# Weight remainders and norm additions moved from VectorE to GpSimd between the stages of a two-block layer stack

## The diff under test

The remainder of the fourth tile in both `half_out` passages, and of the third and fourth tile in both `ffn` passages, goes to GpSimd. In `ffn` ScalarE rounds the fourth tile behind the first slab, and TensorE multiplies the first two slabs with three tiles before it takes the fourth. Six of the seven additions of squares at the end of `ffn` go to GpSimd.

```diff
@@ class Opening @@
-    def gather(self, dve, square, first=1, last=KD):
+    def gather(self, eng, square, first=1, last=KD):
         k = self.k
         for m in range(first, last):
-            dve.wait_ge(self.squared, m + 1)
+            eng.wait_ge(self.squared, m + 1)
             if m > 1:
-                dve.wait_ge(self.gathered, m - 1)
-            k.nc.vector.tensor_tensor(k.rn[:, :], square(0) if m == 1 else k.rn[:, :], square(m), ALU.add).then_inc(self.gathered, 1)
+                eng.wait_ge(self.gathered, m - 1)
+            eng.tensor_tensor(k.rn[:, :], square(0) if m == 1 else k.rn[:, :], square(m), ALU.add).then_inc(self.gathered, 1)
@@ half_out @@
+        @block.gpsimd
+        def _(pool):
+            k.split_low(pool, 3, KD + 3, other=True)
+
...
-            for s in range(2, 4):
-                k.split_low(dve, s, KD + s)
+            k.split_low(dve, 2, KD + 2)
@@ ffn, tensor @@
-            op.project(pe, [(range(KD - 2), range(4))])
+            op.project(pe, [(range(2), range(3)), (range(2), (3,)), (range(2, KD - 2), range(4))])
@@ ffn, scalar @@
-            for s in range(2, 4):
-                k.split_high(act, s, kt.pairs)
+            k.split_high(act, 2, kt.pairs)
             ch = Chain(act, ln_done)
...
                 op.high(act, 0, c.start, c.stop)
+            k.split_high(act, 3, kt.pairs)
             op.square(act, 0, mx[:, 0, :])
@@ ffn, vector @@
-            for s in range(2, 4):
-                k.split_low(dve, s, KF + s - 2)
...
-            op.gather(dve, lambda m: mx[:, m, :])
+            op.gather(dve, lambda m: mx[:, m, :], KD - 1)
@@ ffn, gpsimd @@
+            for s in range(2, 4):
+                k.split_low(pool, s, KF + s - 2, other=s == 2)
+            op.gather(pool, lambda m: mx[:, m, :], 1, KD - 1)
```

## The program it belongs to

```python
def rms_norm(x, gain):
    xf = x.astype(jnp.float32)
    y = xf * lax.rsqrt(jnp.mean(jnp.square(xf), -1, keepdims=True) + EPS)
    return (y * gain.astype(jnp.float32)).astype(x.dtype)

def first_block(x, ...):
    for layer in range(DEPTH):           # 2 layers
        u = rms_norm(x, norm_gains[layer, 0])
        mix = ...                        # ab_mixer, then hgrn2_mixer
        x = x + rms_norm(mix, norm_gains[layer, 1])
        u = rms_norm(x, norm_gains[layer, 2])
        ff = conv_ffn(u, ffn_w_up[layer], ffn_conv_w[layer], ffn_conv_b[layer], ffn_w_down[layer])
        x = x + rms_norm(ff, norm_gains[layer, 3])
    return x
```

## Baseline

| | before |
|---|---|
| median of three | 1735.52 us |
| the profiled execution's time | 1734.39 us |
| its span | 1732.6 us |
| PE busy | 1683.0 us (97%) |
| DVE busy | 1059.4 us (61%) |
| ACT busy | 848.5 us (49%) |
| POOL busy | 431.3 us (25%) |
| granted TensorE clock | 0.997 of full speed |

### Its profile

One profiled execution on the slowest core, in us unless ns is written; L12 is line 12 of the kernel. 1 busy time (PEld: TensorE's weight loads), 2 busy tenths in 40 slices (PEclk: granted clock), 3 DMA queues, 4 the chain that ended last, 5 costly groups with the idle time before them and its releaser, 6 DMA issues. The chain is left out here.

```text
span 1732.6 us, 23553 instructions
## 1 busy us (share of the span) xinstructions
PE 1683.0 (97%) x8234; PEld 1371.2 (79%) x8234; DVE 1059.4 (61%) x1661; ACT 848.5 (49%) x1443; POOL 431.3 (25%) x325
## 2 busy tenths in 40 slices
PE   9999998999999999989999999999999999999997
PEld 6787887877888878767888887888888876777785
DVE  6637454377666643488777757766663367888353
ACT  6757545354333332466656645433342244455573
POOL 1445444101111110015645620111120003332231
PEclk9999999999999999999999999999999999999999
DMA  5312112222223222312221222223222222121121
GB/s 223 129 48 74 37 37 68 74 79 98 97 97 97 97 97 96 100 59 74 73 62 61 74 70 89 79 95 95 97 94 97 97 97 101 57 85 54 49 74 49
DMA packets 40372, 144.30 MB, mean 83 GB/s; under 512 B 4563, under 2 KB 4819, under 8 KB 39781
## 3 DMA queue, kind: packets, MB, share of 16 engines
q1 hardware_dynamic: 40292, 143.26, 24.7%
HBM read 141.11 MB, written 2.13 MB: 83 GB/s over the span
## 5 line engine op out<-in xcount | busy, mean ns | idle before, releaser
L191 PE MATMUL bank<-u_high,w_high 128*128 128x512 f32 x1556 | 634.7, 408 | 7.7 <-DVE w_low L583 2.0
L193 PE MATMUL bank<-u_high,w_low 128*128 128x512 f32 x1556 | 609.1, 391 | 0.0
L192 PE MATMUL bank<-u_low,w_high 128*128 128x512 f32 x1556 | 607.6, 391 | 0.0
L191 PEld LDWEIGHTS bank<-u_high,w_high 128*128 128x128 f32 x1556 | 293.2, 188 | 79.1 <-issue 18.9
L193 PEld LDWEIGHTS bank<-u_high,w_low 128*128 128x128 f32 x1556 | 292.6, 188 | 63.1
L192 PEld LDWEIGHTS bank<-u_low,w_high 128*128 128x128 f32 x1556 | 293.5, 189 | 57.8 <-issue 4.1
L155 ACT ACTIVATE w_high<-w_ring 128x1024 fp32r<-128x1024 f32 x228 | 239.2, 1053 | 185.1 <-PE bank L193 160.1
L164 DVE TENSOR_TENSOR w_low<-w_ring,w_high 128x1024 fp32r<-128x1024 f32 x175 | 222.4, 1275 | 159.8 <-ACT w_high L155 159.1
L164 POOL TENSOR_TENSOR w_low<-w_ring,w_high 128x1024 fp32r<-128x1024 f32 x53 | 127.4, 2414 | 335.0 <-ACT w_high L155 335.0
L929 ACT ACTIVATE conv_up<-bank,col_sb 128x512 f32<-128x512 f32 x88 | 68.6, 779 | 263.5 <-DVE bank L989 263.5
L1058 POOL TENSOR_TENSOR hidden<-conv_up 128x512 f32 x44 | 58.2, 1323 | 487.9 <-DVE conv_up L1000 364.1
(11 more groups left out here) (431 smaller groups left out, 2358.6 us busy)
## 6 DMA issues: line engine op xcount, KB each, us to landing
w_ring<-ffn_up SPq DMA_DIRECT2D x88, 512.0 KB, 3.4
w_ring<-ffn_down SPq DMA_DIRECT2D x44, 512.0 KB, 3.4
w_ring<-c_in SPq DMA_DIRECT2D x32, 512.0 KB, 3.5
w_ring<-g_in SPq DMA_DIRECT2D x16, 512.0 KB, 3.5
w_ring<-m_in SPq DMA_DIRECT2D x12, 512.0 KB, 7.9
w_ring<-fox_in SPq DMA_DIRECT2D x12, 512.0 KB, 4.5
w_ring<-dsa_in SPq DMA_DIRECT2D x12, 512.0 KB, 3.5
w_ring<-ab_out SPq DMA_DIRECT2D x8, 512.0 KB, 4.2
```

Of the source, the lines that this page charges most:

```text
L191: nc.tensor.matmul(out, a[0], b[0], start=start, stop=False)
L192: nc.tensor.matmul(out, a[0], b[1], start=False, stop=False)
L193: return nc.tensor.matmul(out, a[1], b[0], start=False, stop=stop)
```

## A guess before measuring

TensorE is busy 97% of the span, leaving idle time and filler in four passages to gain. Feed-forward passages give 3.5 us, mixers 0.6 us: sum 4.1, taken as 4.0, so 1731.5 us, range 1728.5 to 1735.0.

## On the chip

Slower: a run takes 1.0% more time than it did.

The changed kernel took 1753.86 us (median of six, 1750.81 to 1755.34) against 1735.70 us for the kernel before on the same chip: 1.0104 times as long, 95% interval 1.0093 to 1.0114. It is slower by about 18 us where 4 us less were forecast. The profiled execution took 1753.74 us, with a span of 1751.6 us and a mean granted clock of 0.994 (before 0.997).

What follows compares the result with a forecast made beforehand.

Steps and rivals of the forecast that it cites:

- The six additions run inside the slab loop on GpSimd without cost: End of each feed-forward passage: six additions (4.67 us) fit GpSimd inside the slab loop of 2.1 us a slab, one left.
- The other side that the prediction named: GpSimd's remainders stretch, or VectorE's slab loop slows by a tenth; TensorE waits about 2 us per passage: 1739.5 us; slower: 0.08.
- The 0.84 us wait for the last addition goes: End of each feed-forward passage: the norm's product no longer waits 0.84 us behind the additions on VectorE.
- Both remainders leave the chain ahead of the first slab, so it comes 1.4 us earlier: Behind a feed-forward stage: one rounding and both remainders leave the chain; logarithm, scaling and first slab come about 1.4 us earlier.
- Of an earlier first slab 0.9 us is kept: Behind a feed-forward stage: with three tiles TensorE runs dry before the second slab, so 0.9 us counts as kept.
- Behind a mixer 0.3 us is gained: Behind a mixer: only the second remainder leaves VectorE, root ready 0.35 us before it ends; 0.3 us gained, twice: 0.6 us.
- GpSimd has both fourth tiles ready within 0.5 us of need: Fourth tiles of both kinds of passage: at 2414 ns a remainder, GpSimd should have them ready within 0.5 us of need.

## Review

### Why the prediction was wrong

The cause of the outcome: GpSimd and VectorE do not run side by side when GpSimd reads SBUF and VectorE has two inputs there, and most of VectorE's operations in the passages are of that kind: a slab's remainder, the addition to the residual, and the scaling of the first four slabs (from the fifth on it reads one input from PSUM). Work moved to GpSimd beside them was not taken off VectorE's path, but came back as time in which VectorE stood still, and longer, as GpSimd needs about twice as long for the same work (2.4 against 1.2 us for a remainder, 1.33 against 0.69 us for an addition). With the additions of squares alone on GpSimd the kernel took 1747.32 us, 13.3 us more than before; with GpSimd fills that read nothing in their place, and all else changed, 1740.55 us instead of 1753.86 us, 6.5 us above the kernel before instead of 18.2 (this kernel leaves out the sum of the squares). In the fills kernel VectorE's addition took 0.69 us beside a fill of 0.95 us; beside a GpSimd addition of 1.33 us it takes 1.78.

Point by point:

- **The six additions run inside the slab loop on GpSimd without cost: this step failed.** The loop was taken to stay at 2.1 us a slab. It went to 3.24 us, because each GpSimd addition stretched one VectorE addition from 0.68 to 1.78 us. As TensorE needs about 2.7 us a slab, the loop changed from faster than TensorE to slower, and TensorE waited up to 2.3 us for the last slab. The other side that the prediction named, a slab loop slowed by a tenth and 1739.5 us, had the right place and the wrong size: the loop was slowed by half, not by a tenth.
- **The 0.84 us wait for the last addition goes: right.** It is gone in every kernel with the additions, or fills, on GpSimd, and with fills the passage is 1.1 us shorter than with the additions on VectorE.
- **Both remainders leave the chain ahead of the first slab, so it comes 1.4 us earlier: failed for the same reason.** The root came earlier as forecast, and VectorE was idle: its first scaling began 0.73 us after the first filler product instead of 2.19, 1.46 us earlier. But this scaling lasted 1.98 instead of 0.48 us, until GpSimd's remainder had ended; TensorE's first wait stayed at 1.55 us (1.51 before). The fourth tile's remainder then stretched the scaling of the third slab from 0.74 to 2.87 us. With the additions back on VectorE and all else of the change kept, each passage behind a feed-forward stage was still 2.0 us longer than before, and the kernel took 1739.98 us.
- **Of an earlier first slab 0.9 us is kept: not reached here, and doubtful.** With only the order changed and all work on VectorE, the first product came 1.1 us earlier, but 0.2 us was kept; the kernel took 1735.38 against 1734.19 us. There the fourth remainder still stood in VectorE's way. What the earlier root is worth with that work truly gone was not measured.
- **Behind a mixer 0.3 us is gained: failed.** It cost 1.2 us in each of two passages, by the same block; with only the fourth tile's remainder behind each mixer on GpSimd the kernel took 1738.34 against 1734.06 us.
- **GpSimd has both fourth tiles ready within 0.5 us of need: right.** GpSimd's remainder of the fourth tile was done at 1432.23 in the last passage and at 1056.82 behind the second mixer, there 1.3 us ahead of TensorE's first product, and TensorE's long waits in the slab loop are for a slab's remainder on VectorE, not for a tile.
- **The clock was left out of the sum.** Behind the last wait of the last passage the granted clock averaged 0.75 over 6 us, and it was also lower twice in later stages: about 5 us of the 19 us between the spans, worked out as the missing share of the clock times the window (1.5, 1.7 and 1.7 us). The first goes with the additions on GpSimd: with them alone moved the clock was 0.72 in the 6 us from 1446, at the same place, and no kernel without them fell there. A wait as long (2.25 us) at the end of the passage behind the first feed-forward stage was followed by a clock of 1.00, so what decides it stays open. The two later ones are not shown to come from the change: with only the order changed, and each passage as long as before or 0.2 us shorter, the clock was 0.72 in the 6 us from 774. The kernel before varies by as much: of twenty executions, five with a mean clock of 0.993 to 0.995 took 1736.63 to 1738.63 us, the others, at 0.996 to 0.998, 1733.18 to 1735.00 us. All six of the changed kernel had 0.993 to 0.995.

The prediction priced GpSimd by its mean of 2414 ns, which says nothing of what runs beside it, and it did not ask what VectorE does meanwhile. The trace of the kernel before had the answer: a VectorE subtraction of 128x512 at 2.88 instead of 0.68 us beside a GpSimd remainder. The prediction named such a stretch as an unlikely case, and had no row for its size.

### What to carry to other kernels

Before moving work from VectorE to GpSimd, list what VectorE runs in the same stretch and where its inputs lie. If both are in SBUF and GpSimd's operation reads SBUF, count up to GpSimd's whole duration on VectorE's path (here 1.10 us of an addition of 1.33, and 1.5 and 2.1 us of remainders of 2.40 and 2.60), and compare the loop's new period with that of the engine it feeds: here 2.14 us grew past TensorE's 2.7 us to 3.24 us. The sign in a page is a VectorE whose busy time rises although instructions were taken from it; the place to look is a VectorE row longer than its siblings of the same shape, ending just after a GpSimd row.

### What the runs showed of the hardware

- The block follows the inputs, not the work: beside a GpSimd addition that reads SBUF a VectorE addition took 1.78 us, beside a fill that only writes 0.69 us. An operation of VectorE with one input in PSUM kept its 0.68 us beside a GpSimd remainder. That VectorE's two inputs matter is read from such rows; no run here moved an input. "SBUF — State Buffer" of the Trainium skill, section "Who interferes with whom", makes the same distinction between GpSimd instructions that read and that only write.
- It goes both ways. A GpSimd remainder took 2.60 us instead of 2.40 when VectorE had started just before, and a GpSimd addition 1.71 instead of 1.33 us.
- In the kernel before a VectorE operation with a single SBUF input and a scalar took 1.07 us, begun 1.6 us after a GpSimd remainder, where the fastest of its four took 0.41 us; in another mixer one took 1.40 us, begun 0.18 us after a GpSimd operation, where the fastest of its eight took 0.43 us. The same section of "SBUF — State Buffer" says that such an operation can enter a mode that uses both port pairs and then contends as well; the rows agree, but no run here tested it.
